# Opening by feature, two tiles and the head gates behind the modulation stages, and one gate tile in the first recurrence

**Profiler page.** The page is one execution under the profiler, slowest core; times in us unless marked ns, Lnnn a source line. Parts: engine busy times, 40 slices in busy tenths (PEclk is TensorE's granted clock), DMA queues, the critical chain, the costliest instruction groups (busy, mean ns, idle before and its releaser), DMA issues.

```text
span 950.0 us, 22427 instructions
## 1 busy us (share of the span) xinstructions
PE 923.8 (97%) x9425; PEld 892.8 (94%) x9425; DVE 669.4 (70%) x1254; ACT 438.2 (46%) x808; POOL 105.6 (11%) x133
## 2 busy tenths in 40 slices
PE   6999999999999999999999999999999999999997
PEld 6999888989999999999999999999999999999996
DVE  3778879866577677477766888889435899994553
ACT  6687445424223544553222257465322666662213
POOL 0110011112020110100100001122001222220000
PEclk9999999999999999999999999999999999999998
DMA  9834234444333432315643332232233343323222
GB/s 347 268 87 134 59 97 112 113 128 117 115 102 102 123 85 68 100 56 165 208 127 106 90 89 77 80 90 73 85 96 104 102 119 91 90 78 101 67 67 95
DMA packets 146175, 104.88 MB, mean 110 GB/s; under 512 B 5170, under 2 KB 139000, under 8 KB 144924
## 3 DMA queue, kind: packets, MB, share of 16 engines
q1 hardware_dynamic: 139099, 79.23, 28.6%
q0 software_dynamic: 6352, 22.00, 7.7%
q10 hardware_dynamic: 624, 2.23, 0.6%
HBM read 100.12 MB, written 3.31 MB: 109 GB/s over the span
## 4 chain that ended last, share of the span: by engine, by line
PE 48%; DVE 4%; ACT 3%; issue 2%; POOL 0%; DVEq 0%; ACTq 0%; POOLq 0%
PE G L2153 31%; PE G L2243 16%; DVE x_lo L1680 1%; DVE w_sum L1691 1%; DVE sum_lo L1700 1%; PE R L2164 0%; ACT w_hi L1306 0%; DVE w_lo L1700 0%; ACT w_hi L1219 0%; ACT b L1286 0%; ACT d_hi L1311 0%; POOL w_sum L1164 0%; PE R L2161 0%; DVE val L1711 0%; DVE w_lo L1592 0%
## 5 line engine op out<-in xcount | busy, mean ns | idle before, releaser
L2153 PE MATMUL G<-h_hi,w_hi 128*128 128x272 f32 (+1 forms) x880 | 263.7, 300 | 2.8 <-DVE ff_shift L2099 1.4
L2153 PE MATMUL G<-h_lo,w_hi 128*128 128x272 f32 (+1 forms) x880 | 253.8, 288 | 0.4 <-issue 0.4
L2153 PE MATMUL G<-h_hi,w_lo 128*128 128x272 f32 (+1 forms) x880 | 253.5, 288 | 0.1
L1592 DVE TENSOR_TENSOR w_lo<-raw,w_hi 128x1024 fp32r<-128x1024 f32 (+2 forms) x111 | 117.2, 1056 | 104.4 <-ACT w_hi L1219 103.6
L2153 PEld LDWEIGHTS G<-h_hi,w_hi 128*128 128x128 f32 x880 | 165.7, 188 | 6.2 <-DVE ff_shift L2099 1.7
L2153 PEld LDWEIGHTS G<-h_lo,w_hi 128*128 128x128 f32 x880 | 166.0, 189 | 0.6 <-issue 0.6
L2153 PEld LDWEIGHTS G<-h_hi,w_lo 128*128 128x128 f32 x880 | 165.7, 188 | 0.0
L1219 ACT ACTIVATE w_hi<-raw 128x1024 fp32r<-128x1024 f32 (+2 forms) x111 | 101.4, 914 | 90.6 <-PE G L2153 90.5
L1164 POOL TENSOR_TENSOR w_sum<-raw 128x512 f32<-128x512 f32 x36 | 50.1, 1395 | 318.3 <-DMA raw<-in_w_up 169.8
L2243 PE MATMUL G<-x_hi,sum_hi 128*128 128x272 f32 x288 | 83.7, 291 | 1.2 <-ACT partial L1322 1.1
L2243 PE MATMUL G<-x_hi,sum_lo 128*128 128x272 f32 x288 | 83.4, 290 | 0.0
(11 more groups left out here) (326 smaller groups left out, 2074.2 us busy)
## 6 DMA issues: line engine op xcount, KB each, us to landing
raw<-in_w_in SPq DMA_DIRECT2D x48, 512.0 KB, 4.1
raw<-in_w_up SPq DMA_DIRECT2D x44, 512.0 KB, 4.0
w_ada<-in_w_ada_t POOLq DMA_DIRECT2D x49, 256.0 KB, 3.2
wada<-in_w_ada_s SPq DMA_DIRECT2D x8, 1024.0 KB, 14.3
raw<-in_w_down SPq DMA_DIRECT2D x16, 320.0 KB, 3.2
raw<-in_w_out SPq DMA_DIRECT2D x8, 512.0 KB, 4.1
raw<-in_w_down SPq DMA_DIRECT2D x8, 512.0 KB, 4.1
w_ada_t<-in_w_ada_t POOLq DMA_DIRECT2D x15, 256.0 KB, 3.2
```

What stands on the lines that cost most here:

```text
L1592: dve.tensor_tensor(lo, raw[:, i % RAW, 0:job.nk, 0:job.m], hi.bitcast(F32), ALU.subtract).then_inc(w_lo_done, 1)
L2153: ins = pe.matmul(out, w, x, start=(job.first and k == 0 and p == 0), stop=(job.last and k == job.nk - 1 and p == 2))
```

**Starting point.**

| what | value |
|---|---|
| median of three runs | 952.2 us |
| profiled execution, its own time | 951.82 us |
| span of its profile | 950.0 us |
| TensorE (PE) busy | 923.8 us, 97% |
| VectorE (DVE) busy | 669.4 us, 70% |
| ScalarE (ACT) busy | 438.2 us, 46% |
| GpSimd (POOL) busy | 105.6 us, 11% |
| DMA, mean | 110 GB/s, 104.88 MB |
| DMA, busy tenths in the first five of 40 slices | 9, 8, 3, 4, 2 |
| mean granted TensorE clock | 0.997 of full |

**Computes.**

```python
def trunk(x, c, ...):
    mod = silu(c) @ w_ada + b_ada                 # 1024 -> 6 * 1024
    sh1, sc1, g1, sh2, sc2, g2 = split(mod, 6)
    h = rmsnorm(x, norm_mix) * (1.0 + sc1) + sh1
    y, ... = mixer(h, ...)
    x = x + g1 * y
    h = rmsnorm(x, norm_ffn) * (1.0 + sc2) + sh2
    x = x + g2 * swiglu(h, w_up, w_down)
    return rmsnorm(x, final_norm)

def mixer(h, ...):
    proj = h @ w_in                               # 1024 -> 6152
    hq, hf, hi, hog, gq, gk, gv, ga, gb, gz, gate_a, gate_b = split_cols(proj, IN_SIZES)
    # HGRN2 recurrence on hq, hf, hi; output norm, times silu(hog)
    # causal convolution and silu on gq, gk, gv; l2 norm of q and k;
    # gated delta recurrence with decay from ga and beta from gb; output norm, times silu(gz)
    # y = (sigmoid(gate_a) * (o_hg @ w_pa) + sigmoid(gate_b) * (o_gdn @ w_pb)) @ w_out
```

**Change tried.** The tokens are loaded by feature instead of by row. Their squares are summed over the blocks (ScalarE squares, VectorE adds), one product with a matrix of ones sums over the partitions, and each block is multiplied by the resulting factor; the products with diagonal matrices are dropped. The silu of the conditioning vector is made from exp and a reciprocal. Products of the unit matrix by itself, whose result nobody reads (16, 12, 10 and 12 of them), stand in the plan of the opening. The weights of the first stage are loaded ahead of all projection tiles, and the tiles' loads stand between the stages. Behind the stages now go two key tiles and the head gates; the gates' products accumulate in two R banks, with their weights in a compact array made before the launch. The first stage's products of one tile stand ahead of the next stage's weight products. The last gate tile (gz of head 3) moves from the second delta recurrence to the first, which gave one key tile to the stage before it. The diff, cut to its core:

```diff
-    for c in range(3):
-        do("x_sq", c)
-    do("x_first", 0)
-    do("x_sq", 3)
-    do("x_first", 1)
-    do("x_sq", 4)
-    do("vectors")
-    do("x_first", 2)
+    do("warm", 3, 16)
+    for k in range(KD):
+        do("in_sq", k)
+        if k == 5:
+            do("vectors")
+    do("warm", 3, 12)
     do("c_cols")
-    do("x_first", 3)
-    do("x_first", 4)
+    do("in_sums")
+    do("in_norm", 0)
+    do("in_norm", 1)
     do("split", 0)
-    do("split", 1)
+    do("warm", 1, 10)
     do("ada_rows", 0)
     do("ada_T", 0)
+    do("warm", 1, 12)
     do("h1", 0)
     for j in range(1, STAGES):
+        do("split", (1, 2, 3)[j - 1])
+        do("in_norm", 2 * j)
+        do("in_norm", 2 * j + 1)
+        k = 2 * j - 2
+        do("duo_part", k, 0)
+        if j > 1:
+            do("gab_part", k)
         do("ada_rows", j)
-        do("duo_part", 2 * j - 2, 0)
+        do("duo_part", k, 1)
         do("ada_T", j)
-        do("duo_part", 2 * j - 2, 1)
-        do("duo_part", 2 * j - 1, 0)
-        do("duo_part", 2 * j - 1, 1)
-        if j == STAGES - 1:
-            do("split_hi", 2)
+        do("duo_part", k + 1, 0)
+        do("duo_part", k + 1, 1)
+        if j == 1:
+            do("gab_part", 0)
+        do("gab_part", k + 1)
         do("h1", j)
-    do("split_lo", 2)
     do("sel")
-    gagb = lambda: add("gagb", 0, [dict(w=t["w_in"][:, 3584:3584 + 2 * NH].rearrange("(k p) m -> p k m", p=P),
-                                         nk=KD, src="h", k0=0, m=QUAD + NH, cols=2 * NH)])
+    gagb = lambda: add("gagb", 0, [dict(w=t["w_gab"], nk=KD, src="h", k0=0, m=QUAD + NH, cols=2 * NH)])
 
     def gdn_steps(pair, extra):
         s = [("g_gram", pair, 0), ("g_gram", pair, 1), ("g_tok", pair), ("g_row", pair)]
...
     gk0, gk1, gq0, gq1, gv0, gv1 = gdn_inputs(0)
-    duo(gagb, gk0)
-    around(gk1, [("g_sp",), ("split_hi", 4), ("g_a",), ("split_lo", 4)], [])
-    around(gq0, [("g_sq", 0, 2), ("g_scan",)], [])
-    around(gq1, [("g_sq", 0, 3), ("g_norm", 0, 2)], [("g_rows",), ("c_load",)])
-    around(gv0, [("g_sq", 0, 0), ("g_norm", 0, 3)], [("g_bcast", 0)])
-    around(gv1, [("g_sq", 0, 1), ("g_norm", 0, 0), ("g_rel", 0)], [])
+    mark = len(plan)
+    for one in (gk0, gk1, gagb):
+        one()
+    evac = [s for s in plan[mark:] if s[0] == "evac"]
+    del plan[mark:]
+    plan.append(("duo", 0, 1))
+    do("gab_part", KD - 2)
+    do("gab_part", KD - 1)
+    plan.extend([evac[0], evac[2], ("split", 4), evac[1]])
+    around(gq0, [("g_sp",), ("split_hi", 5), ("g_a",), ("split_lo", 5)], [])
+    around(gq1, [("g_sq", 0, 2), ("g_scan",)], [])
+    around(gv0, [("g_sq", 0, 3), ("g_norm", 0, 2)], [("g_rows",), ("c_load",)])
+    around(gv1, [("g_sq", 0, 0), ("g_norm", 0, 3)], [("g_bcast", 0)])
     gk0, gk1, gq0, gq1, gv0, gv1 = gdn_inputs(1)
-    around(gk0, [("g_norm", 0, 1)], [])
+    around(gk0, [("g_sq", 0, 1), ("g_norm", 0, 0), ("g_rel", 0)], [])
+    around(gk1, [("g_norm", 0, 1)], [])
+    def og(n):
+        return lambda: proj("og", n, COL["hog" if n < NH else "gz"] + n % NH * P)
+
     ahead = [[("g_sq", 1, 2)], [("g_sq", 1, 3)], [("g_norm", 1, 2)], [("g_sq", 1, 0)], [("g_norm", 1, 3)], [],
              [("g_sq", 1, 1)], [("g_norm", 1, 0)], [("g_rel", 1)], [("g_norm", 1, 1)]]
-    weave(gdn_steps(0, ahead), parts_of(gk1, gq0, gq1, gv0, gv1, *hg_inputs("hf", 0), fine=True))
-
-    def og(n):
-        return lambda: proj("og", n, COL["hog" if n < NH else "gz"] + n % NH * P)
+    weave(gdn_steps(0, ahead), parts_of(gq0, gq1, gv0, gv1, *hg_inputs("hf", 0), og(2 * NH - 1), fine=True))
 
     def hg_rest(pair):
 
@@ -308,7 +321,7 @@
         return [*hg_inputs("hi", pair), second, hq1]
 
     weave(gdn_steps(1, []),
-          parts_of(*hg_rest(0), *hg_inputs("hf", 1), *[og(n) for n in range(NH, 2 * NH)], fine=True))
+          parts_of(*hg_rest(0), *hg_inputs("hf", 1), *[og(n) for n in range(NH, 2 * NH - 1)], fine=True))
     weave(braid(hg_steps(0), norm_steps(range(NH, 2 * NH))),
           parts_of(*hg_rest(1), *[og(n) for n in range(NH)], fine=True))
...
+        def bank_of(f):
+
+            f0, gf = first_fill[spot("ada_rows", 0)], first_fill[spot("gab_part", KD - 1)]
+            return 2 + f % 2 if f0 <= f < gf else f % 4
+
+        def user_before(f):
+
+            f0, gf = first_fill[spot("ada_rows", 0)], first_fill[spot("gab_part", KD - 1)]
+            return f - 2 if f0 <= f < gf else f - gf if f < gf + 2 else f - 4
+
+        def slot_before(g):
+
+            return g - 3 if g in (gab_group + 1, gab_group + 2) else g - 2
...
-            load(0)
-            load(1)
+            sp.dma_start(ones[:, :], t["all_ones"]).then_inc(ones_in, 16)
             for j in range(STAGES):
                 for v in range(2):
                     sp.dma_start(wada01[:, j, v, :, :], t["w_ada_s"][j, v]).then_inc(ada_in[j], 16)
-            sp.dma_start(ones[:, :], t["all_ones"]).then_inc(const_in, 16)
+                for i in ((0, 1), (2,), (3,), ())[j]:
+                    load(i)
             sp.dma_start(sel[:, :, :], t["head_select"]).then_inc(const_in, 16)
...
-                if step[0] == "job" or step[0] == "duo" and step[1]:
+                if step[0] == "job" and step[1] > gab + 1 or step[0] == "duo" and step[1:] != duos[0]:
...
-            for c in range(N_CHUNK):
-                act.dma_start(xtok[:, c, :], t["x_prompt"][0, toks(c), :]).then_inc(x_in[c], 16)
-            act.dma_start(xtok[0:DEC, N_CHUNK, :], t["x_sample"].rearrange("b p d -> (b p) d")).then_inc(x_in[N_CHUNK], 16)
+            for j in range(STAGES):
+                act.dma_start(xT[:, 2 * j:2 * j + 2, :], t["x_t"][:, 2 * j:2 * j + 2, :]).then_inc(x_in[j], 16)
...
-                elif name == "x_sq":
+                elif name == "in_sq":
                     ln_exp_tables()
-                    c, L = a[0], length(a[0])
-                    act.wait_ge(x_in[c], 16)
-                    link(act.activation(sq[0:L, :, 0:D // 2], xtok[0:L, c, :].rearrange("p (a d) -> p a d", a=2),
-                                        ACT.Square, accum_out=rn_tok[0:L, c:c + 1]))
-                    link(act.activation(rn_tok[0:L, c:c + 1], rn_tok[0:L, c:c + 1], ACT.Ln, bias=eps[0:L, 0:1],
-                                        scale=1.0 / D))
-                    act.activation(rn_tok[0:L, CHUNKS + c:CHUNKS + c + 1], rn_tok[0:L, c:c + 1], ACT.Exp,
-                                   scale=-0.5).then_inc(x_rn, 1)
-                elif name == "x_first":
-                    c = a[0]
-                    if c < N_CHUNK:
-                        read_banks(n, 0, [(xT[:, 0:4, toks(c)], lambda b: R[:, b, :].rearrange("p (k t) -> p k t", k=4))])
-                    else:
-                        read_banks(n, 0, [(xT[:, :, SEQ:TOK], lambda b: R[:, b, 0:KD * DEC]
-                                           .rearrange("p (k t) -> p k t", k=KD))])
+                    k = a[0]
+                    act.wait_ge(x_in[k // 2], 16)
+                    if k >= 2:
+                        act.wait_ge(in_added, max(k - 2, 1))
+                    act.activation(sq[:, k % 2, :], xT[:, k, :], ACT.Square).then_inc(in_squared, 1)
+                elif name == "in_sums":
+                    ln_exp_tables()
+                    for k, cols_ in enumerate(GROUPS):
+                        act.wait_ge(fill_done, first_fill[n] + k + 1)
+                        act.activation(in_rn[:, cols_], R[:, bank_of(first_fill[n] + k), 0:cols_.stop - cols_.start], ACT.Ln,
+                                       bias=eps[:, 0:1], scale=1.0 / D).then_inc(bank_user["act"], 1)
+                    wait_bank(act, last_bank[n])
+                    act.activation(in_rn[:, :], in_rn[:, :], ACT.Exp, scale=-0.5).then_inc(in_rn_ready, 1)
                 elif name == "c_cols":
                     act.wait_ge(vec_in, 16 * 3)
                     act.activation(vec4[:, 2:3], vec4[:, 1:2], ACT.Exp).then_inc(sp_log, 1)
                     wait_bank(act, first_fill[spot("vectors")] + 1)
-                    loaded[0] = "silu"
-                    act.activation(c_cols[:, :, 0:2], vT[:, NA + VB["c"]:NA + VB["c"] + 2 * KD]
-                                   .rearrange("p (g k) -> p k g", g=2), ACT.Silu).then_inc(c_sig, 1)
+                    act.activation(c_cols[:, :, 0:2], c_in_view, ACT.Exp, scale=-1.0).then_inc(c_exp, 1)
...
-                elif name == "x_sq":
-                    c, L = a[0], length(a[0])
-                    if c == 0:
-                        dve.wait_ge(ident_in, 16)
-                    dve.wait_ge(x_rn, c + 1)
-                    dve.tensor_scalar(x_diag[0:L, c, 0:L], ident[0:L, 0:L], rn_tok[0:L, CHUNKS + c:CHUNKS + c + 1], None,
-                                      ALU.mult).then_inc(diag_ready, 1)
-                elif name == "x_first":
-                    c = a[0]
-                    if c < N_CHUNK:
-                        b = bank(n, 1)
```

(115 more changed lines are left out.)

31 lines of the change are left out of this document (14 added, 17 removed).

**Predicted.** TensorE, busy 97% of the span, was taken to bound the kernel, and the modulation stages its opening; 2.5 us saved there, with perhaps 0.3 us given back in the second recurrence, led to 950.0 us, range 946.5 to 953.5.

**Outcome.** New time over old: 1.012, so slower.

The kernel after takes 962.14 us (median of 4 runs, 960.9 to 965.31) against 952.27 us for the kernel before beside it: ratio 1.012, 95% interval 1.0101 to 1.0138. It is slower by 9.9 us in the medians and 1.2% (some 11 us) in the ratio, outside the range of 946.5 to 953.5 us. The span of its profile is 959.1 us, 9.1 us longer.

A forecast was written before the change was run, and what follows sets the result against it.

The forecast's parts named there:

- a gain of 2.5 us in the opening: Opening: three tiles ride on the stages and end at 45.5 us, where the two-tile part and next full tile ended near 48.
- the modulation weights' transfers bound the opening up to its last stage: Opening: stage products start 5.1 us apart, what 2 MB need at 0.41 MB per us; last weights land near 34.3 us.
- a sum from the last transfer: End of opening: from 34.3 us, 2.0 stage products, 3.5 until features, 4.5 last quarter of three tiles give 44.3 us.
- TensorE's own backlog: End of opening: allowance that takes the sum of 44.3 us to 45.5 us.
- The 1.4 us that I took off for the narrow packets of the gate columns: Opening's loads: 32-byte packets of the gate columns, in a slow stretch of transfers, are gone, estimated at 1.4 us.
- the row-wise opening's products lay under the transfers: Opening, from 7.10 us: products with diagonal matrices go, but most of their time lay under the weights' transfers.
- what follows the stages stays as it was: After the stages: the sum ended with the three tiles and named no further cost before the second recurrence.
- the thinner filler of the second recurrence may give back 0.3 us: Second recurrence: it has one tile of filler less and may give back 0.3 us.
- The stated way to the other side: Features wait for new normalization and VectorE, stages slip 2 us each, thinner filler exposes waits: 955.5 us; slower by over 0.3%: 0.12.

**Why the prediction was wrong.**

The prediction was 950.0 us, from a gain of 2.5 us in the opening; measured were 962.1 us. The main cause of the loss is a chain of work on ScalarE and VectorE behind the three tiles that now end together. A finished key tile has to be copied to the one convolution buffer, take four passes on VectorE (0.5 and three times 0.79 us) and a silu on ScalarE, before the next tile can be copied and its accumulator freed; the head gates' vector work (rows, exponentials, logarithm, two table loads of 1.28 us) stands in the same two queues. Before, only one convolved tile came out of the stages, so the chain had a whole tile of TensorE time, 6 us, to start in; the second key tile's accumulator was free at 54.0 us and wanted at 54.53. After, the first key tile is copied at 50.3 to 51.0 us, but its passes on VectorE stand behind the gates' work, for which VectorE waits 4.00 us, and start only at 56.22 us. So the second key tile is copied only at 60.0 to 60.7 us, and TensorE waits 2.23 us; a wait of VectorE of 5.29 us for the gates' rows delays the next copy, and TensorE waits 2.54 us again. The clock falls to half behind both: a half tile takes 4.64 us instead of the 3.0 us that it takes without the wait. Over these tiles the lag on the kernel before grows by 6.5 us, from 3.8 us to 10.3 us. The 3.8 us are a wait of 2.72 us for the gates' weights and about 1 us of later transfers; of the 10.3 us 9.1 are left at the end of the profile. With the two key tiles' convolutions put ahead of the gates the kernel took 957.9 us, ratio 1.0072 instead of 1.012; with the gates' weights split early as well 956.1 us, ratio 1.0048.

- **That the modulation weights' transfers bound the opening up to its last stage: half right, and the step on which the gain stood failed.** The second stage's weights came as the order of loads lets them, at 24.63 us, 1.2 us later than before. From there TensorE's own work bound it, not the last transfer: the weight products of this stage and the two after it, 1.95 us each, and three tiles of 5.9 us, of which 0.74 us was done, are 22.8 us and end at 47.4 us at the earliest. The kernel before has done the same at 48.5 us. I took 45.5 us, a sum from the last transfer with a guess for "TensorE's own backlog", though the backlog was the longer sum. From the last stage's weight products on, the terms of that sum held (1.96 us, 3.56 us until the features were ready, 4.6 us for the last quarter of the tiles); they began at 42.19 us instead of 34.3. The last weights landed at 36.4 us, 2.1 us later than I had it. The 1.4 us that I took off for the narrow packets of the gate columns no run shows by themselves; with the opening by feature alone, whose gate weights are compact too, the last weights landed at 32.9 us against 33.2 before. With the early split the three tiles in fact ended at 49.4 us: no gain to earn.
- **That the row-wise opening's products lay under the transfers: right.** With the opening by feature alone the kernel took 951.5 us against 951.7, ratio 0.9996, and the five projection tiles from 48.5 to 78.4 us started within 0.01 us of before.
- **What was left out in the opening: a wait by order.** The gates' weights are split into their parts one stage after their first products ask for them, and TensorE waits 2.72 us. With the split moved ahead the first query tile started 2.9 us earlier and the kernel took 959.6 us, ratio 1.0079. The diff showed this: the split of tile 2 stands in the second pass of the loop, its products in the first.
- **That what follows the stages stays as it was: wrong, and the largest error.** The sum ended with TensorE's three tiles, put what comes next at nothing, and asked nothing of the engines that empty their accumulators. In its place the runs showed the two waits of 2.23 and 2.54 us with their slow stretches, the 6.5 us of the main cause.
- **That the thinner filler of the second recurrence may give back 0.3 us: little, as forecast, but a term of this size the runs cannot tell.** TensorE idles 2.5 us from 200 to 300 us, 2.1 us before; of the 2.1, 1.27 us are one stall without a releaser, and with the opening by feature alone only 0.8 us were idle there. With the gate tile put back there, the kernel took 978.1 us, since the first recurrence then lacks filler: TensorE idles 9.3 us from 100 to 200 us instead of 1.1.
- **The stated way to the other side** had stages that slip by 2 us each under the new normalization, and waits that the thinner filler exposes, 955.5 us. The stages did slip, by up to 8.5 us, but by the wait for the gates' split and by more products per stage, not by the new normalization; and the waits came ahead of the recurrences, not in them.

The busy share did not tell any of this. TensorE is busy 97% of the span in both profiles (923.8 of 950.0 us, 929.4 of 959.1 us). The Trainium skill warns of it in "Trainium Kernel Development and Optimization", section "Performance Expectations": busy time of matmuls is a bad measure of how close a kernel is to its limit, because they are pipelined. The trace agrees: products that start 0.125 us apart have records of 0.29 us each. The stretches at half clock count as busy on top.

Not settled: whether some order of this chain has no wait. Putting the convolutions first removed the first wait; moving the gates' functions one tile later removed the second, and TensorE then waited 5.01 us for the gates' scan (957.4 us in all). An order in between was not tried, nor a second convolution buffer, the obvious rival cure: in the kernel after it would let the second key tile be copied while the first waits for its passes. It would not by itself remove the wait left in the fastest variant, where the buffer was free at 56.3 us and ScalarE came to the copy at 63.8. Nor was the stall of 2.0 us at 133 us explained: in the run with only the first convolution moved ahead it and a stretch at half clock behind it took back the 3.0 us won before them, and the profile shows nothing that it waits for.

**What to carry to other kernels.**

When more accumulating tiles are made to end together, write down for each what must happen before its accumulator is free, on which engine and behind what in that engine's queue, and compare it with the time until the next tile asks for that accumulator; here that slack was 0.5 us before the change. When a stage is bound by transfers, sum the bounding engine's own work from every landing, not only from the last, and take the latest end. And a tile of filler is worth what the stretch it fills would idle: the same gate tile cost next to nothing where it left and saved some 14 us where it came.

**What the hardware showed beyond that.**

- After waits of 2.2 and 2.5 us the granted clock went from 1.00 to 0.50, and the first slow stretch cost 1.6 us more. That does not follow from every such wait: in the run with both convolutions first and the early split, a wait of 2.94 us before 64.57 us left the clock at 1.00 in all windows from 56 to 76 us (three of them below), while in the same kernel without the early split a wait of 2.96 us was followed by 0.52. A wait of 5.01 us, in the run with the gates' functions one tile later, was followed by 0.50 to 0.52 from 74 to 80 us.

```profile
62.00:64.00 2.00, 0.00 (x0) 0.00 (x0) 0.00 (x0) 1.99 (x5) 0.00 (x0) 1.00 0.50 121
64.00:66.00 2.00, 1.43 (x11) 1.43 (x12) 1.08 (x2) 0.82 (x5) 0.00 (x0) 1.00 0.47 141
66.00:68.00 2.00, 1.86 (x15) 1.64 (x13) 1.93 (x4) 0.10 (x1) 0.00 (x0) 1.00 0.00 0
```

- In the first recurrence's runs of 68 small 32x32 products TensorE stops before the last 13 with no releaser in the profile: 0.37 us in the kernel after, 2.01 and 1.85 us in two variants that reached the place 3 us earlier, 0.42 and 0.46 us in two that reached it some 4 us earlier, 1.01 us in the one that reached it 6.5 us earlier. What it waits for is open.
